# 48 projection tiles computed inside the sparse attention, queries kept in memory by block, memory rows normed in the front

### Which function is being tuned?

```python
h = rms_norm(x, norm_gain)
(a_u, a_v, a_z, b_q, b_k, b_v, b_z, i_q, i_k, i_w,
 m_q, m_z, g_a, g_b, g_m) = split(h @ w_in)          # 2048 -> 14928 columns
# A: gated MLP in chunks of 128
y_a = (gelu(a_u) * spatial(layer_norm(gelu(a_v))) * silu(a_z)) @ w_branch_a
# B: indexer picks 256 keys for each query, then attention over them
rel = relu(iq . ik)                                  # 16 heads of 64
score = sum_h iw[h] * rel[h];  sel = top_k(causal(score), 256)
y_b = (softmax(q . k[sel]) @ v[sel] * silu(b_z)) @ w_branch_b
# M: cross-attention into 256 memory rows, 4 heads of 256
memn = rms_norm(mem, mem_norm_gain);  kvm = memn @ w_mem_kv
y_m = (softmax(rms(m_q) . rms(km)) @ vm * silu(m_z)) @ w_branch_m
merged = sigmoid(g_a)*y_a + sigmoid(g_b)*y_b + sigmoid(g_m)*y_m
out = x + merged @ w_out
```

### Which lines change?

Three things are changed together.

- The 48 units of `b_z`, `a_u` and `a_z` become "fill" steps: matmuls in between the indexer steps (32 units, spread by block as `FILL` says) and between the attention of block 6 and the mask of block 7 (16 units). Their weights come 1 MB at a time into two buffers of their own. The indexer of block i+2 now runs whole before the attention of block i.
- Queries and indexer queries are staged in four small tiles, stored to device memory, and loaded back one block at a time; the room goes to the fill's weights and `AT`. The final multiplication of the attention's output now also takes in the gate.
- The 256 memory rows are loaded, normed and transposed in the query stage of the front, and the memory stage begins with its key and value projections, whose first weights are loaded during the last attention block.

```diff
     def pe_q(self, e):
...
+            if u in (6, 9):
+                self.pe_tr(e, 32 if u == 6 else 33)
     def act_q(self, e):
...
+            if u == 4:
+                self.act_sq(e, 32)
+                self.act_sd(e, 32)
+            if u in (6, 9):
+                self.act_hT(e, 32 if u == 6 else 33)
+            if u == 7:
+                self.act_sq(e, 33)
+                self.act_sd(e, 33)
...
+        e.wait_ge(*self.SPILL[u % 4].at(u - 4))
+        e.activation(out=self.qst[u % 4], in_=pb[:, 0:512].rearrange("p (c t) -> p c t", c=4), func=AF.Copy).then_inc(self.ACT.mark("q", "T", u), 1)
...
+    def sp_q(self, e):
+
+        for u in range(32):
+            ch, i, qs = self.q_where(u)
+            e.wait_ge(*(self.DVE if u < 16 else self.ACT).at("q", "T", u))
+            dst = (self.iq_d if u < 16 else self.q_d)[i, :, ch % 2 * 512:ch % 2 * 512 + 512]
+            e.dma_start(out=dst, in_=self.qst[u % 4].rearrange("p c t -> p (c t)")).then_inc(self.SPILL[u % 4].mark(u), 16)
+        for u in range(28, 32):
+            e.wait_ge(*self.SPILL[u % 4].at(u))
...
+    FILL = (2, 2, 4, 4, 4, 5, 6, 5, 16)
+
     def idx_ticks(self, i):
 
+        u0, nu = sum(self.FILL[:i]), self.FILL[i]
+        steps = 16 * (i + 1)
         ticks = [("prod0", i, 0)]
+        f = 0
         for n, (c, h) in enumerate(self.idx_steps(i)):
             ticks.append(("idx", i, n))
             if h == 1 and c > 0:
                 ticks.append(("S", i, c - 1))
+            while f * steps < (n + 1) * nu * 16:
+                ticks += self.fill_ticks(u0 + f // 16, f % 16)
+                f += 1
         return ticks + [("S", i, i)]
+
+    def fill_ticks(self, u, k):
+        ticks = [("fill", u, k)]
+        if k == 15:
+            ticks.append(("filled", u, 0))
+            if self.fill_load(u) != self.fill_load(u + 1) and self.fill_load(u) + 2 < 16:
+                ticks.append(("wf", self.fill_load(u) + 2, 0))
+        return ticks
 
     def att_ticks(self, i):
         nt = 4 * (i + 1)
-        ticks = [("mask", i, c8) for c8 in range((nt + 7) // 8)] + [("logit0", i, 0)]
+        ticks = [("logit0", i, 0)]
...
     def dsa_order(self):
         order = self.idx_ticks(0) + self.idx_ticks(1)
         for i in range(NB):
-            a = self.att_ticks(i)
-            b = self.idx_ticks(i + 2) if i + 2 < NB else []
-            na = nb = 0
-            while na < len(a) or nb < len(b):
-                if nb == len(b) or (na < len(a) and na * len(b) <= nb * len(a)):
-                    order.append(a[na])
-                    na += 1
-                else:
-                    order.append(b[nb])
-                    nb += 1
+            order += [("mask", i, c8) for c8 in range((4 * (i + 1) + 7) // 8)]
+            if i + 2 < NB:
+                order += self.idx_ticks(i + 2)
+            order += self.att_ticks(i)
+            if i == NB - 2:
+                u0 = sum(self.FILL[:NB])
+                for f in range(16 * self.FILL[NB]):
+                    order += self.fill_ticks(u0 + f // 16, f % 16)
         return order
...
+    def pe_fill(self, e, u, k):
+        kind, c, hs = self.fill_where(u)
+        if k == 0:
+            q = self.fill_load(u)
+            if u == 0 or self.fill_load(u - 1) != q:
+                e.wait_ge(*self.WF[q % 2].at(q))
+            b, before = self.banks.take(("fill", u), (self.ACT, "filled", u), (5, 7)[u % 2])
+            if before:
+                e.wait_ge(*before[0].at(*before[1:]))
+        wc = c % 2 * 128
+        i = e.matmul(self.bank(self.banks.of(("fill", u))), lhsT=self.wf[self.fill_load(u) % 2][:, k, wc:wc + 128], rhs=self.hT[:, k, hs], start=(k == 0), stop=(k == 15))
+        if k == 15:
+            i.then_inc(self.PE.mark("fill", u), 1)
+
+    def act_fill(self, e, u):
+        kind, c, hs = self.fill_where(u)
+        e.wait_ge(*self.PE.at("fill", u))
+        if kind == 2 and u >= 36:
+            e.wait_ge(*self.POOL.at("gated", u - 4))
+        out = (self.BT[:, c, hs], self.AT[:, c, hs], self.zr[u % 4])[kind]
+        e.activation(out=out, in_=self.bank(self.banks.of(("fill", u))), func=AF.Gelu if kind == 1 else AF.Silu).then_inc(self.ACT.mark("filled", u), 1)
+
+    def pool_fill(self, e, u):
+        kind, c, hs = self.fill_where(u)
+        if kind == 2:
+            e.wait_ge(*self.ACT.at("filled", u))
+            e.tensor_tensor(out=self.AT[:, c, hs], in0=self.AT[:, c, hs], in1=self.zr[u % 4], op=ALU.mult).then_inc(self.POOL.mark("gated", u), 1)
...
+    def sp_dsa(self, e):
+        for i in range(NB):
+            if i >= 2:
+                e.wait_ge(*self.PE.at("masked", i - 2))
+            e.dma_start(out=self.iqb[i % 2], in_=self.iq_d[i].rearrange("p (c t) -> p c t", c=8)).then_inc(self.IQ[i % 2].mark(i), 16)
+            if i >= 2:
+                e.wait_ge(*self.PE.at("sum", i - 2, 8 * (i - 1) - 1))
+            e.dma_start(out=self.qb[i % 2], in_=self.q_d[i].rearrange("p (c t) -> p c t", c=8)).then_inc(self.Q[i % 2].mark(i), 16)
...
     def pool_fin(self, e, i, kvh):
         e.wait_ge(*self.ACT.at("rs", i, kvh))
+        e.tensor_tensor(out=self.osb, in0=self.osb, in1=self.rsum, op=ALU.mult).then_inc(self.POOL.mark("on", i, kvh), 1)
+        e.wait_ge(*self.POOL.at("on", i, kvh))
+        e.wait_ge(*self.ACT.at("filled", 7 if i < 4 else 15))
...
+        e.tensor_tensor(out=bt, in0=four(self.osb), in1=bt, op=ALU.mult).then_inc(self.POOL.mark("BT", i, kvh), 1)
...
     def weights(self):
...
+        w["km", 0] = (0, self.w_mkv, 0, ("fill", 47))
+        w["vm", 0] = (1, self.w_mkv, 1024, ("masked", 7))
+        w["mq", 0] = (2, self.w_in, O_MQ, ("sum", 7, 63))
+        w["km", 1] = (0, self.w_mkv, 512, ("km", "raw", 1, 1))
+        w["vm", 1] = (1, self.w_mkv, 1536, ("vm", 0, 1))
+        w["mq", 1] = (0, self.w_in, O_MQ + 512, ("km", "raw", 3, 1))
...
     def pe_mem(self, e):
...
         self.pe_km(e, 0)
         self.pe_km(e, 1)
-        for n in range(10, 16):
-            self.pe_gate_unit(e, "B", n)
...
+        self.pe_vm(e, 0)
+        self.pe_mnorm(e, "km", 0)
+        self.pe_mnorm(e, "km", 1)
+        for u in range(4):
+            self.pe_mq(e, u)
```

More of the change, by code:

```diff
@@ L182, in plan @@
         self.BT = m.tile("BT", [8, NOWN], BF16)
[L183 to L205, removed]
-        self.x = [m.tile(f"x{i}", [D], F32) for i in range(4)]
[L207 to L212, removed]
+        r_top = m.top
+        KB = 1024
+        self.wbuf = [m.tile(f"wq{i}", [16, 512], BF16) for i in range(2)]
+        self.x = [m.tile(f"x{i}", [D], F32) for i in range(4)]
         xs_top = m.top
@@ L228, in plan @@
         self.posf = m.tile("posf", [32], F32)
+        m.top = bt_top
+        self.hTt = [m.tile(f"hTt{i}", [16, 128], BF16) for i in range(3)]
+        self.kn = [m.tile(f"kn{i}", [4, 256], BF16) for i in range(2)]
+        assert m.top == r_top
         m.top = xs_top
         self.qn = [m.tile(f"qn{i}", [512], BF16) for i in range(4)]
-        m.top = wbase
+        self.qst = [m.tile(f"qst{i}", [4, 128], BF16) for i in range(4)]
+        m.top = r_top
         self.identf = m.tile("identf", [128], F32)
-        m.top = wbase + 16 * 512 * 2
+        m.top = r_top + 16 * KB
@@ L235, in plan @@
         self.trig = [m.tile(f"trig{i}", [32, 24], F32) for i in range(5)]
         self.trig_i = self.trig[1].bitcast(I32)
-        assert m.top <= b1_top
-        m.top = b1_top
+        assert m.top <= r_top + 32 * KB
+        m.top = r_top
+        self.AT = m.tile("AT", [8, NOWN], BF16)
+        l1_top = m.top
+        self.diag = [m.tile(f"diag{i}", [16, 128], BF16) for i in range(2)]
+        self.relu = [m.tile(f"relu{i}", [512], BF16) for i in range(4)]
+        self.iqb = [m.tile(f"iqb{i}", [8, 128], BF16) for i in range(2)]
@@ new lines, in plan @@
+        s1_top = m.top
+        S1 = m.tile("S1", [SEQ], F32)
+        l0_top = m.top
+        self.wf = [m.tile(f"wf{i}", [16, 256], BF16) for i in range(2)]
+        s0_top = m.top
+        assert s0_top == xs_top
+        self.Sb = [m.tile("S0", [SEQ - 512], F32), S1]
+        self.osb = m.tile("osb", [512], F32)
+        self.rsum = m.tile("rsum", [512], F32)
+        self.qb = [m.tile("qb0", [8, 128], BF16)]
+        m.top = r_top + 84 * KB
+        self.memT = m.tile("memT", [16, 256], BF16)
@@ new lines, in plan @@
+        n_top = m.top
+        self.negmT = m.tile("negmT", [32, 128], BF16)
+        self.Pb = [m.tile(f"P{i}", [512], BF16) for i in range(4)]
+        junk_top = m.top
+        self.junkb = m.tile("junkb", [SEQ // 2], BF16).bitcast(mybir.dt.uint8)
+        m.top = junk_top
+        self.lmin = m.tile("lmin", [512], F32)
+        self.negc = m.tile("negc", [1024], BF16)
+        self.qb.append(m.tile("qb1", [8, 128], BF16))
+        self.zr = [m.tile(f"zr{i}", [512], BF16) for i in range(4)]
@@ L241, in plan @@
+        small_top = m.top
+        self.gms = m.tile("gms", [8], F32)
+        self.vsm = [m.tile(f"vsm{i}", [16], F32) for i in range(4)]
+        m.top = l0_top
```

(72 more changed lines are left out.)

290 lines of the change are left out of this document (112 added, 178 removed).

### What does the profiler show before the change?

The page is one execution under the profiler, slowest core; times in us unless marked ns, Lnnn a source line. Parts: engine busy times, 40 slices in busy tenths (PEclk is TensorE's granted clock), DMA queues, the critical chain, the costliest instruction groups (busy, mean ns, idle before and its releaser), DMA issues.

```text
span 2323.0 us, 30721 instructions; the slowest of 8 cores (2297.5 to 2323.0 us)
## 1 busy us (share of the span) xinstructions
PE 2039.2 (88%) x9472; PEld 876.2 (38%) x9472; DVE 959.3 (41%) x1476; ACT 938.3 (40%) x1782; POOL 381.2 (16%) x499
## 2 busy tenths in 40 slices
PE   2999988888888998989084999999989999999989
PEld 1777441222222222223031444444444444444434
DVE  2886134776685775949910101100641111111111
ACT  3886155566767675766043224612421111111000
POOL 0344541010000000000000100102522121211200
PEclk9999995587988797999587999999999999999999
DMA  8667320000000000000006977244346355363496
GB/s 191 191 192 146 46 30 1 1 1 1 1 1 1 1 1 1 1 1 1 0 1 130 142 109 109 37 73 77 51 74 103 55 82 82 58 106 55 70 201 152
DMA packets 108826, 149.48 MB, mean 64 GB/s; under 512 B 4992, under 2 KB 95360, under 8 KB 104064
## 3 DMA queue, kind: packets, MB, share of 16 engines
q0 software_dynamic: 93120, 90.64, 26.7%
q1 hardware_dynamic: 10656, 47.41, 7.0%
q10 hardware_dynamic: 4896, 9.46, 1.1%
HBM read 229.75 MB, written 8.39 MB: 103 GB/s over the span
## 4 chain that ended last, share of the span: by engine, by line
PE 73%; DVE 9%; DMA 6%; ACT 5%; issue 5%; POOL 2%; DVEq 0%; ACTq 0%; POOLq 0%; SPq 0%
PE ps L314 46%; PE ps L790 7%; PE ps L802 6%; DVE junkb L864 5%; PE ps L902 3%; ACT relu L815 3%; PE ps L917 3%; PE ps L904 2%; PE ps L918 2%; DMA w<-w_in 2%; DMA wkv<-w_in 2%; DMA w<-w_out 2%; PE ps L383 1%; POOL diag L826 1%; DVE xs L523 1%
## 5 line engine op out<-in xcount | busy, mean ns | idle before, releaser
L314 PE MATMUL ps<-hT,w 128*128 128x512 bf16 x2816 | 638.1, 384 | 43.1 <-DMA w<-w_in 36.9
L815 ACT ACTIVATE relu<-ps 128x512 bf16<-128x512 f32 x576 | 341.7, 598 | 225.3 <-PE ps L790 219.1
L864 DVE TENSOR_SCALAR_CACHE_REDUCE junkb<-S,bis 128x512 bf16<-128x512 f32 (+7 forms) x160 | 418.0, 2612 | 20.0 <-DVE bis L868 0.9
L314 PEld LDWEIGHTS ps<-hT,w 128*128 128x128 bf16 x2816 | 278.0, 99 | 383.5 <-issue 60.2
L802 PE MATMUL ps<-relu,diag 128*128 128x512 bf16 x576 | 254.5, 442 | 53.0 <-ACT relu L815 52.7
L790 PE MATMUL ps<-ikT,iqT 64*128 64x512 bf16 x576 | 252.5, 445 | 17.8 <-POOL diag L826 17.8
L1511 ACT ACTIVATE sg<-ps 128x512 f32<-128x512 f32 x96 | 57.2, 597 | 435.0 <-PE ps L314 435.0
L925 ACT ACTIVATE P<-ps 128x512 bf16<-128x512 f32 x288 | 171.5, 596 | 123.3 <-PE ps L904 122.3
L314 PE MATMUL ps<-w,hT 128*128 128x512 bf16 x768 | 171.6, 379 | 0.0
L1527 DVE TENSOR_TENSOR sg<-ps,sg 128x512 f32<-128x512 f32 x64 | 44.3, 692 | 287.1 <-PE ps L314 287.1
L940 POOL TENSOR_TENSOR BT<-osb,rsum 128x512 bf16<-128x512 f32 x16 | 20.3, 1266 | 829.5 <-ACT rsum L935 829.5
(11 more groups left out here) (198 smaller groups left out, 2030.3 us busy)
## 6 DMA issues: line engine op xcount, KB each, us to landing
w<-w_in POOLq DMA_DIRECT2D x28, 2048.0 KB, 16.4
x<-xall SPq DMA_DIRECT2D x32, 1024.0 KB, 5.9
w<-w_mkv POOLq DMA_DIRECT2D x4, 2048.0 KB, 20.1
xo<-xown SPq DMA_DIRECT2D x32, 256.0 KB, 7.3
w<-w_out POOLq DMA_DIRECT2D x4, 2048.0 KB, 24.5
y<-ot ACTq DMA_DIRECT2D x32, 256.0 KB, 6.8
wbr<-w_b POOLq DMA_DIRECT2D x4, 1024.0 KB, 20.3
wbr<-w_m POOLq DMA_DIRECT2D x4, 1024.0 KB, 20.4
```

The source lines that it names most:

```text
L314: i = e.matmul(self.bank(b)[:, 0:n], lhsT=lhs(k), rhs=rhs(k), start=(k == 0), stop=(k == kc - 1))
L815: e.activation(out=self.relu[n % 4], in_=self.bank(self.banks.of(("prod", i, n))), func=AF.Relu).then_inc(self.ACT.mark("relu", i, n), 1)
L864: e.tensor_scalar(out=self.junkb[:, 0:nk], in0=Sv, scalar1=mid, scalar2=0.0, op0=ALU.is_ge, op1=ALU.add, accum_out=cnt).then_inc(DVE.mark( ...
```

### How fast was the old version?

| what | us |
|---|---|
| median of 3 runs (lowest, highest) | 2335.12 (2324.93, 2546.36) |
| profiled execution | 2324.56 |
| its span, slowest core | 2323.0 |
| spans of the 8 cores | 2297.5 to 2323.0 |
| TensorE busy | 2039.2 (88%) |
| VectorE busy | 959.3 (41%) |
| ScalarE busy | 938.3 (40%) |
| GpSimd busy | 381.2 (16%) |
| mean granted TensorE clock, this core | 0.915 |

### Faster or slower?

The edit cost 12.0% of the run time.

The changed kernel takes 2661.47 us (median of 4 runs, 2605.49 to 2779.59), the kernel before 2332.34 us (median of 4). The change makes the kernel 12% slower: the ratio is 1.1196 (95% interval 1.113 to 1.1262), without three slow runs: two of the changed kernel, in which one die ran at a lower clock than the other, and the one of 2546.36 us of the kernel before. The profiled run of the changed kernel took 2611.61 us.

What follows compares the result with a forecast made beforehand. TensorE in the sparse attention was taken as short of work, not speed. From 2323 us, 97, 177 and 27 came off, 8 and 30 were added: 2060, unprofiled 2072; predicted 2075 us, 2025 to 2170.

Steps and rivals of the forecast that it cites:

- An indexer step at 0.68 us, with a filler matmul inside: Sparse attention: 576 indexer steps, each with two indexer matmuls and about one filler, a little above the ReLU; 392 us.
- 805 were forecast: Whole sparse attention after the change, fillers inside: 805 us, 97 less than the roughly 902 us before.
- The strongest counter-case: Unmixed indexer phases keep the clock at 0.50 although filled: steps 1.25 us, attention 330 us more, near 2400 us.
- "slower": Outcome that the changed kernel is slower than before; chance 0.03, against 0.93 for faster by over 2%.
- Unmixing: Indexer run apart from the attention steps: no term of its own in the sum, only the case near 2400 us.
- 392 and 38 us: Attention: 576 indexer steps at 0.68 us, 392; 32 fillers whose SiLU or GELU sits between two ReLUs, 1.2 us each, 38.
- An attention step: Sparse attention: 288 attention steps of four matmuls at 0.233 us each, 268 us.
- 177 us of units: 48 units of 16 matmuls, 3.68 us from start to start, moved out of TensorE-limited stages into the attention; 177 us less.
- 27 us wait for weights: After the attention TensorE stands 27 us for weights that could not be loaded before; taken out.
- 30 us of new weight waits: Memory stage: 30 us added for weight loads, with fewer long units to hide them.
- The two rows more in the front: Front: 8 us added for norm and transposes of two more rows.
- The hidden bisection: Last bisection, 119 us: covered by attention step 6 and sixteen fillers (59 us); its excess is within a 48 us term.

### Why was the prediction wrong?

The forecast was 2075 us (2025 to 2170); the kernel takes 2661 us in the median and 2611.6 us in the profiled run (span 2609.9 us). The main cause is TensorE's clock. The changed kernel runs the indexer steps of a block whole, as one indexer phase, before the attention steps of another block. In these phases the granted clock is 0.50, that is 1.2 instead of 2.4 GHz, with TensorE busy 92 to 93% of two stretches of 150 us; on all 8 cores none of the 40 phases of blocks 3 to 7 leaves 0.50. With the very same work, only the 16 matmuls of a fill unit issued in one run instead of one by one and their activation two steps later, the mean clock over the kernel rose from 0.798 to 0.937 and the span fell from 2609.9 to 2345.5 us: 264 us. TensorE stood no less in that kernel's attention (193 us idle, 186 in the changed kernel), so these 264 us are the pace of its matmuls. How they divide between the closed runs and the later activation was not measured.

- **An indexer step at 0.68 us, with a filler matmul inside.** This is the step that failed. The term was sized for a full clock, because the early 0.50 of the kernel before was read as shortage of work that a fill would end. At half clock a step with a filler takes 1.51 us from start to start. The 480 steps of blocks 3 to 7 took 724 us, where the forecast's 430 us for all 576 steps, with the activations of the fill, gives them 358. The whole attention took 1372 us where 805 were forecast, a miss of 567 us and practically the whole error. The strongest counter-case had named just this (half clock, 1.25 us a step, 2400 us), with a step still 0.26 us too short; "slower" had a chance of 3%, though the trace of before showed indexer steps alone staying at 0.50 with TensorE busy 35 of 40 us. TensorE was already busy there, so more work was no reason for the clock to rise.
- **Unmixing was free in the sum.** It was the costly part. In the kernel before with only its order changed to unmixed, and no fill at all, the span rose from 2323.0 to 2508.7 us, and the clock did not rise once inside the phases of blocks 3 to 7 on any core. In the mixed order of before it came back 11 times on the slowest core between 430 and 1100 us, each time within 5 us of a run of four attention matmuls. With the fill inside the old mixed order (its activations replaced by copies, so without their table loads) the span was 2263.5 us at a mean clock of 0.949.
- **What pushes the clock down was not in the sum.** TensorE stands at each entry to a phase: for the mask chunks, for the diagonal and for the first ReLU; and it stands at a fill unit's activation with its table load (2.60 us, read in the kernel with diagonals and masks moved). With diagonals and masks moved, the span fell by 80 us to 2529.5 us; 21 of the 40 phases got the clock back among the mask transposes, and all 21 lost it again. With the activations later and without table loads as well, 29 of the 40 got it back and none of the 29 lost it; 11 stayed at half, and the cores of one execution took 2200.7 to 2331.7 us. What decides whether a phase gets the clock back is open.
- **Even at full clock the sizes were too small.** In this last kernel, on the core that kept 1.00, a step with a filler took 0.86 us from start to start and one without 0.73. Over 80 us, with 61 fillers to 98 steps, a step took 0.82 us, where the forecast's 392 and 38 us over 576 steps, with 512 fillers, make 0.75: at least 40 us in all. An attention step took 1.0 us from start to start, not 0.93, because busy time was taken for elapsed time: 20 us. The attention of that core took 982 us against 805; the other 117 us, entries and the last bisection among them, were not divided further.
- **The later stages came out near, in part by luck.** Taking 177 us of units and a 27 us wait for weights out, and adding 30 us of new weight waits, gave 174 us less; the trace shows 186 us less. But there were no new weight waits: TensorE waited 36.9 us for the two weight transfers there in the kernel before and 18.5 us in the changed one, 18.4 us less where the terms say 3 us more. The two rows more in the front, put at 8 us, cost 3.
- **The hidden bisection was right in kind.** The 62.4 us that TensorE waited for the last mask are gone (its longest wait for a mask chunk is now 7.1 us), but that is small beside the 264 us that came back with the clock.

The Trainium skill says in "TensorE: Matmul & The Clock Gate", section "What's actually happening", that the throttled state is the default and that activity releases it. The stretches here agree on the two levels; the attention matmuls of the changed kernel at half clock (807 to 809 us) start 0.43 us apart, which is its 426.7 ns ("Wait — 56ns, not 53.3ns?"). A full busy time alone did not bring the clock back here: in the kernel with diagonals and masks moved and the activations later, one core was busy 100 of 100 us in steps of product, fill and weighted sum and stayed at 0.50. In the kernel with closed fills it was back before a run of 16 matmuls, 5.24 us long, had ended.

### What carries over to other kernels?

A high busy share at half clock is no sign of a well-fed TensorE: read the granted clock of each stretch beside it, and count matmuls per microsecond. Of the ways tried here, a fill in closed runs brought the clock back in every phase, and one matmul between two waits, with nothing dense beside it, in none of blocks 3 to 7; so try closed runs first, and give waiting steps something dense that restores the clock after each stand. Before an even mixing of two stages is undone, ask which of the two held the clock for both.

### What did the runs show of the hardware that was not expected?

- The clock depends on what went before. The same instruction pattern held 1.00 for 80 us on one core and 0.50 for 100 us on another in one execution. Both had lost it in a stand of 3.6 to 3.7 us; one regained it among the mask transposes, the other did not.
- Indexer steps of two matmuls can lose a full clock without a stand. In the kernel with closed fills they kept 1.00 through whole stretches of 40 us with a wait of 0.25 us at every other step, and 19 times on the 8 cores they fell to half with no idle time above 0.28 us in the 8 us before. A stand of 1.43 us, two indexer steps after the clock had risen, was followed by half clock 2 us later.
- Steps with a fill matmul inside did not: in 29 phases that had regained the clock, in the kernel without stands at the fill's activations, none lost it again.
- In one execution the cores of an eight-core program can differ by 6% in span (2200.7 to 2331.7 us) with the two dies alike (medians 2272.0 and 2277.3 us).
